# A feed-forward layer in sevens: two of four weight sums by adding transfers, tiled weights, and three ordinary pairs instead of four

## The edit

`PLAIN` goes from 4 to 3, so each layer has 19 pairs in sevens instead of 18. Of the four weight sums of a pair in sevens two are now made by transfers that GpSimd issues and that add to what lies at their destination in on-chip memory: the sum of the two up blocks in place, and the gate block added to the first up block, for which this block is loaded a second time (256 KB a pair). VectorE makes the other two. The signs of some terms change with that. The steps that prepare x move between the ordinary pairs. The large weights are laid out in tiles of 128 columns ahead of the launch, so that the rows of a tile that go to one partition are contiguous.

```diff
-PLAIN = 4
+PLAIN = 3
...
-            def tiles(w, k0, k1, col):
-                return w[k0 * P:k1 * P, col].rearrange("(k p) c -> p k c", p=P)
+            def tiles(w, k0, k1, m):
+                return w[m, :, k0:k1, :]
...
+                    if kind == "pair" and g:
+                        J = PAIRS * layer + n
+                        if n < 2:
+                            sp.wait_ge(x_summed, 4 * layer + 4)
+                        if J >= 2:
+                            sp.wait_ge(blk_lo, 7 * (J - 2) + 5)
+                        sp.dma_start(crossed(J).rearrange("p (k c) -> p k c", c=P),
+                                     tiles(ffn_w_up[layer], 0, 4, PLAIN + n)).then_inc(crossed_in[J % 2], 16)
...
                 def w_sum_2(j):
...
                     if J:
-                        dve.wait_ge(blk_lo, 7 * J - 2)
-                    dve.tensor_tensor(w_sum[:, 0, :], up[:, 0:512], up[:, 512:1024], ALU.add).then_inc(w_summed, 1)
-                    dve.tensor_tensor(w_sum[:, 2, :], gate[:, 0:512], up[:, 0:512], ALU.subtract).then_inc(w_summed, 1)
-                    dve.wait_ge(w_summed, 4 * J + 1)
-                    dve.tensor_tensor(w_sum[:, 1, :], w_sum[:, 0, :], gate[:, 0:512], ALU.subtract).then_inc(w_summed, 1)
+                        dve.wait_ge(blk_lo, 7 * J - 4)
+                    dve.tensor_tensor(w_sum[:, 2, :], raw[:, (q + 1).slot(4), 0:512], raw[:, q.slot(4), 0:512], ALU.add).then_inc(w_summed, 1)
...
-                    if c + 2 == PLAIN:
-                        x_low(1)
-                        x_low(2)
                     if c == 1:
...
+                    if c + 2 == PLAIN:
+                        x_low(0)
+                        x_low(1)
+                        x_low(2)
                     dve.wait_ge(units_done, n.start + 2)
...
-                    else:
-                        w_sum_2(1)
...
-                    if c + 3 == PLAIN:
-                        x_low(0)
                     if c + 2 == PLAIN:
                         x_low(3)
...
                         ahead(b)
+                        if not last and b == 0:
+                            w_sum_2(j + 1)
                         if not last and b == (0 if j else 3):
                             w_sum_4(j + 1)
...
-                        if b == 5 and j + 2 <= PAIRS_OF[j >= PAIRS_OF[1][0]][-1]:
-                            w_sum_2(j + 2)
...
+            def weight_sums(layer):
+
+                for j in range(PAIRS):
+                    q, J = raw_of_pair(layer, j), PAIRS * layer + j
+                    gate, up = raw[:, q.slot(4), :], raw[:, (q + 1).slot(4), :]
+                    pool_e.wait_ge(landed[(q + 1).slot(4)], ((q + 1).turn(4).v + 1) * 16)
+                    pool_e.dma_start(up[:, 0:512], up[:, 512:1024], accum_op=ALU.add).then_inc(ups_ok[J % 2], 16)
+                    pool_e.wait_ge(landed[q.slot(4)], (q.turn(4).v + 1) * 16)
+                    pool_e.wait_ge(crossed_in[J % 2], 16 * (J // 2 + 1))
+                    pool_e.dma_start(crossed(J), gate[:, 0:512], accum_op=ALU.add).then_inc(crossed_ok[J % 2], 16)
```

More of the change, by code:

```diff
@@ L478, in trunk_step @@
         w_summed, x_scaled, x_summed = sem("w_summed"), sem("x_scaled"), sem("x_summed")
+        crossed_in, crossed_ok, ups_ok = ([sem(f"{n}{t}") for t in range(2)] for n in ("crossed_in", "crossed_ok", "ups_ok"))
         xs_hi_ok, xs_lo_ok = sem("xs_hi_ok"), sem("xs_lo_ok")
@@ L490, in trunk_step @@
         EARLY_W = [(t[:, 0, :], t[:, 1, :]) for t in early]
-        W_SUM = (None, None, 1, 0, 2, 3, None)
         def block_bank(J, b):
@@ L499, in block_w, with crossed, block_of @@
             return EARLY_W[b - 1] if j == 0 and b in (1, 2) else BLOCK_W[b]
-        def block_of(b, q):
+        def crossed(J):
+            return w_sum[:, J % 2, :]
+        def block_of(b, q, J):
             if b < 2:
                 return raw[:, q.slot(4), 512 * b:512 * b + 512]
-            if b == 6:
-                return raw[:, (q + 1).slot(4), 512:1024]
-            return w_sum[:, W_SUM[b], :]
+            if b in (3, 6):
+                return raw[:, (q + 1).slot(4), 512 * (b // 6):512 * (b // 6) + 512]
+            return crossed(J) if b == 4 else w_sum[:, 2 + (b == 5), :]
         def smp_bank(q):
@@ L550, in gate_up @@
                 def gate_up(g, f):
-                    return tiles((ffn_w_gate, ffn_w_up)[g][layer], 0, KT, slice(f * P, (f + 1) * P))
+                    return tiles((ffn_w_gate, ffn_w_up)[g][layer], 0, KT, f)
                 def down_tile(half, d):
                     k0, k1 = ((0, 6), (6, FH))[d % 2]
-                    return tiles(ffn_w_down[layer], FH * half + k0, FH * half + k1, slice(d // 2 * P, (d // 2 + 1) * P))
+                    return tiles(ffn_w_down[layer], FH * half + k0, FH * half + k1, d // 2)
                 for l, (kind, n, g) in enumerate(LOADS):
@@ L602, in _ @@
                     table[i][half] = sp.value_load(page_table[i:i + 1, half:half + 1], min_val=0, max_val=cache_k.shape[1] - 1)
-                    load(At(UNIT["conv_in"] + 2 * i + half), tiles(conv_w_in[0], 0, KT, slice(half * D + i * P, half * D + (i + 1) * P)))
+                    load(At(UNIT["conv_in"] + 2 * i + half), tiles(conv_w_in[0], 0, KT, KT * half + i))
                 if i == 0:
@@ L615, in _ @@
             for i in range(KT):
-                load(At(UNIT["conv_out"] + i), tiles(conv_w_out[0], 0, KT, slice(i * P, (i + 1) * P)))
+                load(At(UNIT["conv_out"] + i), tiles(conv_w_out[0], 0, KT, i))
                 if i in (1, 3, 5):
@@ L627, in _ @@
                 for j in range(3):
-                    load(At(UNIT["qkv"] + 3 * h + j), tiles(attn_w_qkv[0], 0, KT, slice(j * D + h * P, j * D + (h + 1) * P)))
+                    load(At(UNIT["qkv"] + 3 * h + j), tiles(attn_w_qkv[0], 0, KT, KT * j + h))
                 if h == 0:
@@ L635, in _ @@
             for i in range(4):
-                load(At(UNIT["w_o"] + i), tiles(attn_w_o[0], 0, KT, slice(i * P, (i + 1) * P)))
+                load(At(UNIT["w_o"] + i), tiles(attn_w_o[0], 0, KT, i))
             sp.wait_ge(units_done, UNIT["w_o"])
@@ L1447, in x_high @@
                     own, hi, _ = XS[b]
-                    act.activation(hi, own, ACT.Copy).then_inc(xs_hi_ok, 1)
+                    act.activation(hi, own, ACT.Copy, scale=1.0 if b else -1.0).then_inc(xs_hi_ok, 1)
                 def high(j, b):
@@ L1456, in high @@
                         act.wait_ge(landed[(q + 1).slot(4)], ((q + 1).turn(4).v + 1) * 16)
-                    else:
-                        act.wait_ge(w_summed, 4 * J + (3, 1, 2, 4)[b - 2])
-                    act.activation(block_w(j, b)[0], block_of(b, q), ACT.Copy).then_inc(blk_hi, 1)
+                    elif b == 3:
+                        act.wait_ge(ups_ok[J % 2], 16 * (J // 2 + 1))
+                    elif b == 4:
+                        act.wait_ge(crossed_ok[J % 2], 16 * (J // 2 + 1))
+                    else:
+                        act.wait_ge(w_summed, 2 * J + (1 if b == 2 else 2))
+                    act.activation(block_w(j, b)[0], block_of(b, q, J), ACT.Copy).then_inc(blk_hi, 1)
                 def h_high(f):
@@ L1991, in x_low @@
                     own, hi, lo = XS[b]
-                    dve.tensor_tensor(lo, own, hi.bitcast(F32), ALU.subtract).then_inc(xs_lo_ok, 1)
+                    if b:
+                        dve.tensor_tensor(lo, own, hi.bitcast(F32), ALU.subtract).then_inc(xs_lo_ok, 1)
+                    else:
+                        dve.scalar_tensor_tensor(lo, own, -1.0, hi.bitcast(F32), ALU.mult, ALU.subtract).then_inc(xs_lo_ok, 1)
                 def w_sum_2(j):
                     q, J = raw_of_pair(layer, j), PAIRS * layer + j
-                    gate, up = (raw[:, (q + g).slot(4), :] for g in range(2))
-                    for g in range(2):
-                        dve.wait_ge(landed[(q + g).slot(4)], ((q + g).turn(4).v + 1) * 16)
+                    dve.wait_ge(landed[q.slot(4)], (q.turn(4).v + 1) * 16)
+                    dve.wait_ge(ups_ok[J % 2], 16 * (J // 2 + 1))
                     if J:
-                        dve.wait_ge(blk_lo, 7 * J - 2)
-                    dve.tensor_tensor(w_sum[:, 0, :], up[:, 0:512], up[:, 512:1024], ALU.add).then_inc(w_summed, 1)
-                    dve.tensor_tensor(w_sum[:, 2, :], gate[:, 0:512], up[:, 0:512], ALU.subtract).then_inc(w_summed, 1)
-                    dve.wait_ge(w_summed, 4 * J + 1)
-                    dve.tensor_tensor(w_sum[:, 1, :], w_sum[:, 0, :], gate[:, 0:512], ALU.subtract).then_inc(w_summed, 1)
+                        dve.wait_ge(blk_lo, 7 * J - 4)
+                    dve.tensor_tensor(w_sum[:, 2, :], raw[:, (q + 1).slot(4), 0:512], raw[:, q.slot(4), 0:512], ALU.add).then_inc(w_summed, 1)
                 def w_sum_4(j):
                     q, J = raw_of_pair(layer, j), PAIRS * layer + j
-                    dve.wait_ge(w_summed, 4 * J + 3)
+                    dve.wait_ge(w_summed, 2 * J + 1)
```

(21 more changed lines are left out.)

## The program it belongs to

```python
D_MODEL, DEPTH = 1024, 4
D_FF = -(-8 * D_MODEL // (3 * 256)) * 256        # 2816 = 22 tiles of 128

def swiglu(h, w_gate, w_up, w_down):
    return (jax.nn.silu(h @ w_gate) * (h @ w_up)) @ w_down
...
        xp = xp + swiglu(rmsnorm(xp, norm_ffn[i]), ffn_w_gate[i], ffn_w_up[i], ffn_w_down[i])
        xs = xs + swiglu(rmsnorm(xs, norm_ffn[i]), ffn_w_gate[i], ffn_w_up[i], ffn_w_down[i])
```

## Baseline

| | before |
|---|---|
| time, median of three runs | 2051.75 us |
| span of the profiled execution | 2049.0 us |
| TensorE busy | 2003.5 us (98%) |
| VectorE busy | 1416.2 us (69%) |
| ScalarE busy | 1060.2 us (52%) |
| GpSimd busy | 255.0 us (12%) |
| bytes moved by transfers | 208.22 MB, mean 102 GB/s |
| chain that ended last | PE 82%, DVE 7%, POOL 4%, ACT 3%, issue 2% |

### Its profile

The page is one execution under the profiler, slowest core; times in us unless marked ns, Lnnn a source line. Parts: engine busy times, 40 slices in busy tenths (PEclk is TensorE's granted clock), DMA queues, the critical chain, the costliest instruction groups (busy, mean ns, idle before and its releaser), DMA issues.

```text
span 2049.0 us, 41542 instructions
## 1 busy us (share of the span) xinstructions
PE 2003.5 (98%) x16576; PEld 1937.9 (95%) x16576; DVE 1416.2 (69%) x2412; ACT 1060.2 (52%) x1842; POOL 255.0 (12%) x253
## 2 busy tenths in 40 slices
PE   8999999999899999999999979999999999999999
PEld 7999999997599999999999859999999989999999
DVE  4994697468768946974466765895597269937952
ACT  5563465365355634653777753563365355624642
POOL 3000000169420000001111124000000120000001
PEclk8999999999999999999999999999999999999999
DMA  6233333244222333333532253233333313333332
GB/s 187 75 104 93 103 103 99 77 134 107 78 66 80 104 93 103 104 98 88 175 109 89 87 210 87 83 95 94 99 110 91 114 53 91 97 93 110 104 98 80
DMA packets 350021, 208.22 MB, mean 102 GB/s; under 512 B 9897, under 2 KB 340553, under 8 KB 349812
## 3 DMA queue, kind: packets, MB, share of 16 engines
q1 hardware_dynamic: 345988, 198.26, 33.4%
q0 software_dynamic: 3472, 6.96, 1.0%
q10 hardware_dynamic: 384, 0.55, 0.1%
HBM read 194.53 MB, written 8.60 MB: 99 GB/s over the span
## 4 chain that ended last, share of the span: by engine, by line
PE 82%; DVE 7%; POOL 4%; ACT 3%; issue 2%; DMA 1%; ACTq 0%; SPq 0%; POOLq 0%; DVEq 0%
PE acc L681 44%; PE pair L881 18%; PE acc L881 9%; PE bank L881 4%; POOL conv L2575 4%; PE pair L1083 1%; PE pair L762 1%; PE bank L1103 1%; DVE xn L1983 1%; DVE w_lo L1842 1%; PE pair L1058 1%; DMA hist_rows<-in_state_pool 1%; DVE w_lo L2019 1%; DVE block L2019 1%; DVE xt L2053 0%
## 5 line engine op out<-in xcount | busy, mean ns | idle before, releaser
L1316 ACT ACTIVATE w_hi<-raw 128x768 fp32r<-128x768 f32 (+1 forms) x220 | 199.3, 906 | 429.9 <-PE acc L681 426.7
L681 PE MATMUL acc<-h_hi,w_hi 128*128 128x260 f32 x1408 | 399.5, 284 | 0.0
L681 PE MATMUL acc<-h_lo,w_hi 128*128 128x260 f32 x1408 | 398.2, 283 | 0.0
L681 PE MATMUL acc<-h_hi,w_lo 128*128 128x260 f32 x1408 | 397.6, 282 | 0.0
L1842 DVE TENSOR_TENSOR w_lo<-raw,w_hi 128x768 fp32r<-128x768 f32 (+1 forms) x220 | 241.8, 1099 | 216.8 <-ACT w_hi L1316 211.4
L681 PE MATMUL acc<-xin_hi,w_hi 128*128 128x260 f32 x1152 | 331.8, 288 | 6.1 <-DVE w_lo L1842 4.9
L681 PE MATMUL acc<-xin_hi,w_lo 128*128 128x260 f32 x1152 | 325.5, 283 | 0.0
L681 PE MATMUL acc<-xin_lo,w_hi 128*128 128x260 f32 x1152 | 324.9, 282 | 0.0
L681 PEld LDWEIGHTS acc<-h_hi,w_hi 128*128 128x128 f32 x1408 | 265.2, 188 | 0.6
L681 PEld LDWEIGHTS acc<-h_hi,w_lo 128*128 128x128 f32 x1408 | 265.0, 188 | 0.0
L681 PEld LDWEIGHTS acc<-h_lo,w_hi 128*128 128x128 f32 x1408 | 264.8, 188 | 0.0
(11 more groups left out here) (441 smaller groups left out, 5301.3 us busy)
## 6 DMA issues: line engine op xcount, KB each, us to landing
raw<-in_ffn_w_gate SPq DMA_DIRECT2D x88, 512.0 KB, 4.0
raw<-in_ffn_w_up SPq DMA_DIRECT2D x88, 512.0 KB, 5.2
raw<-in_ffn_w_down SPq DMA_DIRECT2D x64, 384.0 KB, 3.6
raw<-in_ffn_w_down SPq DMA_DIRECT2D x64, 320.0 KB, 3.3
raw<-in_attn_w_qkv SPq DMA_DIRECT2D x24, 512.0 KB, 3.9
raw<-in_conv_w_in SPq DMA_DIRECT2D x16, 512.0 KB, 4.1
raw<-in_conv_w_out SPq DMA_DIRECT2D x8, 512.0 KB, 4.4
in_mix<-in_cache_k SPq DMA_DIRECT2D x8, 512.0 KB, 5.3
```

The source lines that it names most:

```text
L681: last = pe.matmul(acc[:, b, 0:HALF], w[:, w_tile * P:(w_tile + 1) * P], v[:, h * HALF:(h + 1) * HALF], start=start and t == 0, stop=stop ...
L1316: act.activation(w_hi[n.slot(2)][:, 0:cols], raw[:, q.slot(4), 0:cols], ACT.Copy).then_inc(split_hi, 1)
```

## Forecast, written ahead of the run

TensorE was taken to bound the kernel where the change acts, with VectorE tight in the ordinary stage. From 2051.75 us: -5.8 (saved matmuls), +13.9 (later split), -1 (VectorE's relief) gave 2059 us, range 2046 to 2078.

## Measured

Slower: a run takes 0.51% more time than it did.

The kernel after the change takes 2060.65 us (median of eight runs, 2055.84 to 2068.35), beside 2052.42 us of the kernel before in the same comparison (2048.08 to 2054.31). The ratio is 1.0051, 95% interval 1.0035 to 1.0068: slower by half a per cent. (The quotient of the two medians alone is 1.0040; the ratio with its interval is used throughout.) The profiled executions took 2051.75 and 2063.48 us and have spans of 2049.0 and 2061.4 us, 12.4 us apart.

What follows compares the result with a forecast made beforehand.

Steps and rivals of the forecast that it cites:

- The saved matmuls: Feed-forward stage on TensorE: one pair more in sevens saves 12 matmuls of 0.12 us, 5.8 us over four layers.
- Three low parts of x ahead of the last split: Last ordinary pair: three VectorE steps of about 1.16 us delay split and TensorE some 3.5 us, 13.9 us over four layers.
- four of the six waits for splits: Before the change, second ordinary pair: one TensorE wait like the 0.77 us one in each layer, four of six such waits.
- VectorE's relief: Behind the last split VectorE has less to do: 1 us given back of 4.8 us waited for started sums.
- The adding transfers keep up: Pairs in sevens: adding 256 KB takes an estimated 5 us, which just fits a pair of 10.1 us.
- The strongest way to the other side: Ordinary stage: VectorE's low parts fit its waiting, the last split isn't delayed, time 2046 us; no separate chance given.

## Looking back

### Why the prediction was right

I forecast 2059 us, slower, and 2060.65 us were measured. The main cause of the loss is the one that I named: with one ordinary pair fewer, VectorE's preparation of x stands ahead of the last weight split, and TensorE stands for it. That the number came out so close is in part luck: terms of the sum that I left out or sized wrong cancelled. In the profiled execution its waits for splits grew from 5.2 to 21.8 us. With the three low parts of x made behind the last split instead, and all else as changed, they fell to 7.8 us. With the ordinary pair put back and all else left as changed the kernel took 2045.68 us (0.9976 of before), so taking that pair away costs about 15 us net. Point by point:

- **The saved matmuls, -5.8 us.** Right in size: 48 matmuls fewer at 0.12 us are 5.8 us, and a pair in sevens takes 10.1 us before and after.
- **Three low parts of x ahead of the last split, +13.9 us.** Right in mechanism and in size: in layer 0 the three stand between 77.73 and 81.19 us, 3.46 us, and with them moved behind the split the waits for splits fell by 14.0 us. But the split came 5.0 us later in each layer, not 3.5. The other 1.5 us I didn't see: ScalarE, in an order that the change left as it was, now takes the high part of an x block ahead of the high part of the third pair's gate tile, and VectorE stands 1.48 us for that in every layer. All waits for splits grew by 16.6 us. I had also taken four of the six waits for splits of before to be at this place; only two were (0.8 and 0.7 us, in layers 0 and 3). In layers 1 and 2 there was some room, and 3.6 of the 5.0 us reached TensorE.
- **Not in my sum: the granted clock.** During the wait, or about 1 us behind its end, TensorE's granted clock fell from 2.4 to 1.2 GHz, and the last ordinary unit took 7.5 to 8.3 us instead of 5.8. With idle time filled by five matmuls in each layer, so that the clock stayed at 1.00 while the split came as late as ever, the kernel took 2052.82 us (1.0020 of before, against 1.0051). That is 6 us of the loss; the units themselves got 8.0 us shorter, but in two layers the added matmuls outlasted the wait by 0.7 to 0.8 us.
- **VectorE's relief, -1 us.** Mis-sized, and the step of the working that failed: I wrote that the weight sums taken from VectorE are no term, since in the steady sevens TensorE doesn't wait for them, and gave back only 1 us of the waits for started sums (first block products that ScalarE copies out). In the steady sevens that holds. But VectorE enters the sevens late, and there the relief counts: the waits for the started sums went from 4.8 us to none, and the kernel with the ordinary pair put back and the rest as changed was 5 us faster than before by the times, 6.8 us by the traces. That it is the sums and not the tiled weights is read from the trace, where ScalarE stood for a sum; no run takes the two apart.
- **The adding transfers keep up.** Right: I allowed 5 us for adding 256 KB, and the two of each pair landed 3.4 and 4.0 us after issue. The Trainium skill gives a fit for transfers issued by GpSimd (page "DMA: Bandwidth & Descriptors", section "Anatomy of one DMA — SWDGE (gpsimd) path"): 2.0 us plus the bytes at 436 GB/s. By it 256 KB would be an estimated 2.6 us. The adding transfers here took 3.4 and 4.0 us, more than that, and the measurement decides.

So the clock left out (8.0 us) and the delay on ScalarE (2.7 us of the waits) stand against the relief taken too small (5.8 us), and about half of the 10.7 us cancelled. By the traces the terms are -5.8 (matmuls), +16.6 (waits for splits), +8.0 (clock) and -6.8 (relief), together +12.0 us, where my sum had +7.1, and the spans differ by 12.4 us. The times differ by 8.2 us between the medians, about 10 us by the ratio. The single executions of the kernel after the change spread over 12.5 us, and the slowest had the lowest mean clock (2068.35 us at 0.985, 2055.84 us at 0.993).

The strongest way to the other side, that VectorE's low parts would find room in its own waiting, did not come: the three followed one another without a gap, and the wait that VectorE did have among these pairs, 1.48 us for ScalarE, lay ahead of them and was new. With the three low parts made behind the split the kernel took 2053.35 us (1.0031 of before). The waits for splits fell to 7.8 us, but a wait of 1.7 us came up at the first block of the sevens in each layer. Moving the work within the stage gives part of the loss back. Whether the rest is VectorE's total work in a stage one pair shorter, or the 1.48 us for which it stood for ScalarE there as well, was not separated.

### What to carry to other kernels

A stage shortened on the engine that bounds it (here by 96 matmuls, 11.5 us) has to be checked against what the other engines do beside it, whatever their average over the kernel says: VectorE was busy 69% of the whole, but 33.6 of 34.6 us over three ordinary pairs of layer 0 before the change. When a count changes, the steps on every engine that are placed by that count move, and the order has to be read again on each: here one on ScalarE came ahead of a weight tile. Relief for an engine was worth 6.8 us here where it was behind, at the start of the sevens, and nothing where it kept up. And a new wait of TensorE of a few microseconds should be priced together with the slow matmuls behind it: here 3.6 to 4.8 us of standing cost another 1.8 to 2.5 us.

### What the runs showed of the hardware

The granted clock fell with waits of 3.6 to 4.8 us in all four layers: during the two of 4.8 us, and behind the two of 3.6 us, when TensorE had worked again for about 1 us. The wait of 0.77 us in the kernel before left it at 1.00. With the low parts behind the split the waits were shorter, 1.4 us at the split and 1.7 us at the first block, in layers 0 and 3 alike: in layer 0 the clock fell right behind the second, in layer 3 it stayed at 1.00. So the same waits did not cost the same each time, which may be part of why executions of one kernel spread so far. Matmuls whose results nobody reads (4.45 us in each layer) kept it at 1.00, at no cost in the layers with 4.8 us of wait and at 0.7 to 0.8 us in those with 3.6.

Two adding transfers of 256 KB a pair, with 256 KB more of loads (1.25 MB in all), came with a rise of the transfers' busy share in a pair of 10.1 us from 0.44 to 0.69, and in the steady sevens TensorE took no longer for a pair (10.07 and 10.08 us).
